# A MoE trunk on one core: a thirteenth weight piece outside the ring, pieces one slot down, and products that wait for half a quarter

## The chip, the cores and the metric

The kernel runs on one core of a Trainium2 chip. The metric is the device time of one execution in microseconds, the median of several. Engines: PE is TensorE, DVE is VectorE, ACT is ScalarE, POOL is GpSimd, SP is SyncE, whose queue issues all the DMAs here.

## The reference

One layer over 256 frames of width 2048, all fp32. What matters:

```
xn   = rms_norm(h);  proj = xn @ w_in + b_in                # 2048 -> 3584
y_a  = windowed attention with sinks;  y_b = spatial gating
merged = sig(..)*(y_a @ w_a) + sig(..)*(y_b @ w_b)          # gates: 2048 -> 4096
h    = h + merged @ w_out                                   # the dense stage ends here
xn2  = rms_norm(h)
group = top-1 of 4 groups; experts = top-2 of the 8 in it; combine weights
for e in 32 experts:                                        # FF = 256
    hid = silu(xn2 @ w_gate[e]) * (xn2 @ w_up[e])
    h  += (hid * combine[:, e]) @ w_down[e]
out  = rms_norm(h)
```

Each expert has 6 MB of weights (2 MB each of gate, up and down), 201 million bytes for all 32.

## The kernel before, in words

**Dense stage.** Up to about 551 us every dense weight goes through four raw buffers, is split into a high part by ACT and a low part by DVE, and is multiplied three times by PE (L1477 to L1479).

**Experts.** They are taken in eight quads of four. For each expert at most 32 tokens are gathered (`CAP = 32`), so four experts fill 128 columns. A quad has these steps on PE: `gather` multiplies the residual (stationary, one block of 128 channels) by a selection matrix and gives the transposed, selected activations `xe`, in four quarters of four channel blocks; the gate/up products (`gate_up_first` L1788 for quad 0, `gate_up` L1811 for the others) run as four column groups of 32 (`c`), the partial sums of which `fold_parts` (L1831) adds; `down_block` (L1845); `scatter` (L1942) adds the rows back. In the first quad the order is quarter by quarter: gather a quarter (L1889), DVE multiplies it by the norm gain in two halves (`half_quarter`, L1330), then all four experts' products with this quarter. Two quarters (0 and 1) are gathered from `tiles0`, a compact copy of the residual times its inverse root that ACT lays out (`lay_out`, L813), with the unscaled selection `hot`. Quarters 2 and 3 are gathered from the residual itself, whose channel blocks are strided, with `sel`, the scaled selection. The other quads gather as quarters 2 and 3 do (L1897).

**The ring.** Expert weights come as pieces of 1 MB, 24 for a quad: 16 of gate/up, 8 of down. Quad 0 has its gate/up pieces by quarter (`gate_up_at(0, j, k4) = 4*k4 + j`; gate and up halves, two transfers of 512 KB), the others by expert. The ring has 22 slots (`RING`), in 11 pairs of 16 KB per partition at scattered places (`pair_kb`); piece n sits in slot n % 22. From piece 48 on (`WIDE = 2`) up to the last gate/up pieces, a transfer is wide: one of 2 MB fills a pair, for two pieces, n even.

**What sets the order.** SP issues everything in one program order and waits before each transfer: `load_slot` is called for pieces 0 to 21 between the dense loads as their places become free (they overlap buffers of the dense stage), and then for all the others in order, each behind a wait for the piece that held its place:

```
gone = n + 1 - RING if is_wide(n) else n - RING
if is_down(gone):   wait d_used (first half of a down stage) or d_full (all of it)
else:               wait gu_used (gate/up pieces used so far)
```

`gate_up` adds 2 to `gu_used` for each half of an expert of quad 1; in wide quads 4 for each whole expert. `d_used` grows after the half with f = 0 of a down stage. Issues appear in the trace at L492 and L487 (gate and up pieces of quad 0 and of quads 1 and 7), L481 (down pieces), L476 and L472 (wide gate/up and wide down).

PE waits for a piece at its product, by the number of arrivals that its slot has had (`arrived`).

Of the kernel before, what the change touches and what calls it, by code (L numbers as in the profile page):

```python
# [32 lines left out]
P = 128  # L33
KB = 1024
CHUNK, HEAD, Q_PER_KV = 64, 64, 4
COLS = 512
# [8 lines left out]
WIDE = 2  # L45
LOWEST = -3.0e38
# [20 lines left out]
def build_trunk(nc, a, out):  # L67
# [27 lines left out]
    with ExitStack() as ctx:  # L95
# [37 lines left out]
        tiles0 = [at(f"tiles0{q}", kb, [P, 4, TT, P]) for q, kb in enumerate((184, 194.5))]  # L133
# [123 lines left out]
        g_in, gv_in, spatial_in, sink_in = (sem(n) for n in ("g_in", "gv_in", "spatial_in", "sink_in"))  # L257
# [96 lines left out]

        def arrived(n):

            return sum((16 - 16 * (m % 2) if is_wide(m) else 16) if m >= 4 * QUAD else 32
                       for m in range(n % RING, n + 1, RING))
# [43 lines left out]
        def _(sp):  # L402
# [35 lines left out]
            sp.dma_start(sink_row[:], wide(a["attn_sinks"])).then_inc(sink_in, 16)  # L438
# [3 lines left out]
            sp.dma_start(gv[:], wide(a["norm_v_g"])).then_inc(gv_in, 16)  # L442
# [19 lines left out]
            def load_slot(n):  # L462

                qd, m = divmod(n, PIECES)
                dst = slot[n % RING]
                if is_wide(n):
                    if n % 2:
                        return
                    home = (n % RING) // 2
                    if is_down(n):  # L470
                        to = bass.AP(ring, ring_at(pair_kb[home]), [[ring_row, P], [D, 2], [1, D]])
                        sp.dma_start(to, wd_wide_v[QUAD * qd + (m - 4 * QUAD) // 2, :, :, :]).then_inc(slot_in[n % RING], 16)  # L472
                    else:
                        src = (wg_v, wu_v)[gate_up_homes(qd, m // 4).index(pair_kb[home])]
                        to = bass.AP(ring, ring_at(pair_kb[home]), [[ring_row, P], [FF, KT], [1, FF]])
                        sp.dma_start(to, src[QUAD * qd + m // 4, :, :, :]).then_inc(slot_in[n % RING], 16)  # L476
                elif is_down(n):
                    u, v = divmod(m - 4 * QUAD, QUAD if qd < LAST else 2)
                    if qd < LAST:
                        src = wd_v[QUAD * qd + v, :, u, :]  # L480
                        sp.dma_start(dst, src).then_inc(slot_in[n % RING], 16)  # L481
                    else:
                        src = wd_v[QUAD * qd:QUAD * qd + QUAD, :, v, u * COLS:(u + 1) * COLS].rearrange("e p n -> p e n")
                        sp.dma_start(dst.rearrange("p (e n) -> p e n", e=QUAD), src).then_inc(slot_in[n % RING], 16)
                elif qd:
                    j, h, u = m // 4, m // 2 % 2, m % 2
                    sp.dma_start(dst.rearrange("p (k f) -> p k f", f=FF),  # L487
                                 (wg_v, wu_v)[u][QUAD * qd + j, :, 8 * h:8 * h + 8, :]).then_inc(slot_in[n % RING], 16)
                else:
                    k4, j = divmod(m, 4)  # L490
                    for h, w in enumerate((wg_v, wu_v)):
                        sp.dma_start(dst[:, h * KB:(h + 1) * KB].rearrange("p (k f) -> p k f", f=FF),  # L492
                                     w[QUAD * qd + j, :, 4 * k4:4 * k4 + 4, :]).then_inc(slot_in[n % RING], 16)
# [94 lines left out]
        def _(act):  # L588
# [221 lines left out]
            def lay_out(q):  # L810

                for t in range(TT):
                    act.activation(tiles0[q][:, :, t, :],  # L813
                                   resid[:, t, :].rearrange("p (d k) -> p k d", k=KT)[:, 4 * q:4 * q + 4, :],
                                   ACT.Copy, scale=rstd[:, 2 * TT + t:2 * TT + t + 1]).then_inc(tiles0_made, 1)
# [3 lines left out]
            lay_out(0)  # L819
            act.wait_ge(lg_full, TT + 1)  # L820
            lay_out(1)
# [135 lines left out]
        def _(dve):  # L957
# [79 lines left out]
            dve.wait_ge(sink_in, 16)  # L1037
# [91 lines left out]
            def rounds_v(n, r, first, last=False):  # L1129
# [9 lines left out]
                if first:  # L1139
                    inverse_mean(1, SGU_W)  # L1140
                    dve.wait_ge(gv_in, 16)
# [333 lines left out]
        def _(pe):  # L1475
# [304 lines left out]
            def gate_up_first(j, k4):  # L1780

                n = gate_up_at(0, j, k4)
                if j == 0:
                    pe.wait_ge(xe_by_dve, k4 + 1)
                pe.wait_ge(slot_in[n % RING], arrived(n))
                w = slot[n % RING].rearrange("p (u k f) -> p u k f", u=2, k=4)
                for c in range(4):
                    mm = pe.matmul(gu_bank(0, j)[c * CAP:(c + 1) * CAP, :], xe[:, 4 * k4 + c, j, :], w[:, :, c, :],  # L1788
                                   start=k4 == 0, stop=k4 == 3)
                mm.then_inc(gu_used, 1)  # L1790

            def gate_up(qd, j, h):
# [4 lines left out]
                if j == 0:  # L1797
                    pe.wait_ge(xe_by_dve, 2 * qd + h + 3)
                    pe.wait_ge(xe_by_act, 8 * (qd - 1) + 4 * h + 4)
                n = gate_up_at(qd, j, 2 * h)  # L1800
                if is_wide(n):
                    if h == 0:
                        pe.wait_ge(slot_in[n % RING], arrived(n))
                        pe.wait_ge(slot_in[(n + 2) % RING], arrived(n + 2))
                else:
                    pe.wait_ge(slot_in[n % RING], arrived(n))
                    pe.wait_ge(slot_in[(n + 1) % RING], arrived(n + 1))
                w = pair[n % RING // 2][:].rearrange("p u (k f) -> p u k f", f=FF)
                for i in range(8):
                    c = i % 4  # L1810
                    mm = pe.matmul(gu_bank(qd, j)[c * CAP:(c + 1) * CAP, :], xe[:, 8 * h + i, j, :],  # L1811
                                   wide_columns(qd, j, 8 * h + i) if is_wide(n) else w[:, :, i, :],
# [22 lines left out]
            def down_block(qd, f, b):  # L1835

                for e in range(QUAD):
# [3 lines left out]
                    elif qd == LAST:  # L1841
                        w = slot[down_at(qd, f, b) % RING][:, e * COLS:(e + 1) * COLS]
                    else:
                        w = slot[down_at(qd, f, e) % RING][:, b * COLS:(b + 1) * COLS]
# [6 lines left out]
            def down(qd):  # L1851
                pe.wait_ge(hid_made, QUAD * qd + QUAD)
                for f in range(2):
                    for e in range(QUAD):
                        n = down_at(qd, f, e)
                        if not is_wide(n):
                            pe.wait_ge(slot_in[n % RING], arrived(n))
                        elif f == 0:
                            pe.wait_ge(slot_in[(n + e) % RING], arrived(n + e))
# [7 lines left out]
            def gather(qd, quarters=range(KT // 4)):  # L1867

                for q in quarters:
                    if qd == 0 and q < 2:  # L1870
                        pe.wait_ge(tiles0_made, TT * q + TT)
# [5 lines left out]
                    if q == 2 and qd:  # L1877
                        pe.wait_ge(xe_by_dve, 2 * qd + 3)
# [49 lines left out]
            def scatter(qd, units):  # L1928
                for u in units:
# [8 lines left out]
                    elif u == 0:  # L1938
                        pe.wait_ge(xe_by_dve, 2 * qd + 6)
# [54 lines left out]
            for b in range(NC):  # L1994
                for f in range(2):
                    n = down_at(LAST, f, b)
                    pe.wait_ge(slot_in[n % RING], arrived(n))
# [61 lines left out]
```

## Time and profile before

| | |
|---|---|
| Time, median of 3 runs | 1005.11 us (1004.39 to 1005.2) |
| Profiled execution, its own time | 1004.42 us |
| Its span | 1002.7 us, so 1.7 us lie around it |
| PE busy | 958.0 us, 96% |
| DVE, ACT busy | 394.4 us (39%), 330.3 us (33%) |
| DMA | 310.15 MB, 309 GB/s over the span |
| Mean granted clock of PE | 0.982 |

PE is busy nearly throughout. The DMA is not: in the forty slices of the span its rate is between 160 and 280 GB/s in the dense stage, 386 GB/s in the slice that starts at 526 us, and 421 to 428 GB/s in nearly all of the slices from 577 us to 952 us. The matmul ends are modelled, and a busy PE with small column groups is not at its peak, so the two halves of the span have to be read apart.

### The profile page before, as it was taken

Reading aid. Unit: us, or ns where it says so; the run is one execution under the profiler, and the core shown is the slowest. Engines: PE = TensorE matmul, PEld = TensorE weight load, DVE = VectorE, ACT = ScalarE, POOL = GpSimd, SP = SyncE. Lnnn points to the kernel's source line nnn. Section 1 sums busy time; section 2 is a strip of 40 time slices with the busy share of each in tenths; the row PEclk is TensorE's granted clock in tenths of the full one; section 3 lists DMA queues with packets and bytes.
Section 4 is the critical chain, followed back from the end, with each engine's and each line's share of the span. In section 5 each row is a group of like instructions: output and inputs, shape, how many; then the busy total and the mean of one; then the engine's idle time right before and its main releaser. Section 6 shows DMA issues by size and latency. Waiting matters only on the chain.

```text
span 1002.7 us, 12663 instructions
## 1 busy us (share of the span) xinstructions
PE 958.0 (96%) x5156; PEld 672.4 (67%) x5156; DVE 394.4 (39%) x542; ACT 330.3 (33%) x477; POOL 2.7 (0%) x14
## 2 busy tenths in 40 slices
PE   8999999999999999999999999999999897988995
PEld 7888888788888888888788556646464542726341
DVE  5746666665455455556443412120303021120204
ACT  5435554654334333343334311111111110201123
POOL 1000000000000000000000000000000000000000
PEclk9999999999999999999999999999999998989998
DMA  9755445558666566575779999999999999999995
GB/s 322 262 187 193 161 176 199 166 178 268 211 223 234 190 240 205 195 261 197 280 259 386 387 421 422 428 427 427 427 427 427 428 428 426 427 427 428 425 400 197
DMA packets 83729, 310.15 MB, mean 309 GB/s; under 512 B 10408, under 2 KB 11488, under 8 KB 70368
## 3 DMA queue, kind: packets, MB, share of 16 engines
q1 hardware_dynamic: 83680, 309.45, 80.3%
q8 instruction: 36, 0.59, 0.2%
q14 instruction: 13, 0.11, 0.0%
HBM read 307.33 MB, written 2.10 MB: 309 GB/s over the span
## 4 chain that ended last, share of the span: by engine, by line
PE 84%; DMA 12%; ACT 2%; DVE 1%; issue 1%; DVEq 0%; SPq 0%; ACTq 0%
PE bank L1477 16%; PE bank L1479 16%; PE bank L1478 16%; PE bank L1897 9%; PE bank L1811 7%; DMA ring<-in_w_e_up 6%; PE bank L1845 5%; DMA ring<-in_w_e_down 4%; PE bank L1942 4%; PE bank L1831 2%; PE bank L1788 1%; DMA pair<-in_w_e_down 1%; PE bank L1889 1%; PE bank L1547 1%; PE bank L1555 1%; PE bank L1964 1%
## 5 line engine op out<-in xcount | busy, mean ns | idle before, releaser
L963 DVE TENSOR_TENSOR wlo<-raw,whi 128x2048 fp32r<-128x2048 f32 x91 | 208.4, 2291 | 194.4 <-ACT whi L594 194.2
L594 ACT ACTIVATE whi<-raw 128x2048 fp32r<-128x2048 f32 x91 | 174.4, 1917 | 249.8 <-PE bank L1479 245.4
L1477 PE MATMUL bank<-whi,actT_hi 128*128 128x512 f32 x576 | 227.2, 394 | 0.5 <-DVE wlo L963 0.5
L1479 PE MATMUL bank<-wlo,actT_hi 128*128 128x512 f32 x576 | 224.5, 390 | 0.0
L1478 PE MATMUL bank<-whi,actT_lo 128*128 128x512 f32 x576 | 224.3, 389 | 0.0
L1477 PEld LDWEIGHTS bank<-whi,actT_hi 128*128 128x128 f32 x576 | 108.1, 188 | 25.4 <-issue 1.4
L1479 PEld LDWEIGHTS bank<-wlo,actT_hi 128*128 128x128 f32 x576 | 108.1, 188 | 22.8
L1478 PEld LDWEIGHTS bank<-whi,actT_lo 128*128 128x128 f32 x576 | 108.2, 188 | 21.6
L1811 PE MATMUL bank<-ring,xe 128*32 128x512 f32 x736 | 96.2, 664 | 13.5 <-DMA ring<-in_w_e_up 10.2
L1897 PEld LDWEIGHTS bank<-sel,resid 128*128 128x128 f32 x448 | 98.8, 311 | 6.1 <-issue 6.1
L1897 PE MATMUL bank<-sel,resid 128*128 128x128 f32 x448 | 101.1, 384 | 0.0
L1387 DVE TENSOR_TENSOR resid<-bank,resid 128x512 f32<-128x512 f32 x64 | 44.3, 692 | 117.4 <-PE bank L1942 117.4
L843 ACT ACTIVATE gu_rows<-bank 128x512 f32<-128x512 f32 x32 | 19.1, 597 | 174.2 <-PE bank L1811 151.2
L1811 PEld LDWEIGHTS bank<-ring,xe 128*32 128x32 f32 x736 | 23.7, 116 | 70.2 <-issue 68.1
L1942 PE MATMUL bank<-out_rows,selT 128*128 128x512 f32 x128 | 63.2, 615 | 1.5 <-issue 0.8
L1379 DVE TENSOR_TENSOR hid<-bank,s_act 128x64 f32<-128x64 f32 x32 | 7.1, 224 | 125.3 <-ACT s_act L849 125.3
L1942 PEld LDWEIGHTS bank<-out_rows,selT 128*128 128x128 f32 x128 | 20.5, 188 | 44.1 <-issue 44.1
L1831 PEld LDWEIGHTS bank<-fold,gu_rows 128*128 128x128 f32 x256 | 31.5, 192 | 26.2 <-ACT gu_rows L843 21.8
L834 ACT ACTIVATE xe<-bank,gP 128x128 f32<-128x128 f32 x56 | 16.0, 368 | 92.2 <-PE bank L1897 92.2
L1342 DVE TENSOR_TENSOR xe<-bank,gP 128x512 f32<-128x512 f32 x14 | 9.7, 692 | 88.2 <-PE bank L1897 88.2
L1831 PE MATMUL bank<-fold,gu_rows 128*128 128x32 f32 x256 | 32.8, 273 | 9.3 <-ACT gu_rows L843 9.3
L1845 PE MATMUL bank<-ring,hid 128*32 128x512 f32 x320 | 35.4, 593 | 1.0 <-DMA ring<-in_w_e_down 1.0
(239 smaller groups left out, 772.3 us busy)
## 6 DMA issues: line engine op xcount, KB each, us to landing
ring<-in_w_e_up SPq DMA_DIRECT2D x23, 2048.0 KB, 33.2
ring<-in_w_e_gate SPq DMA_DIRECT2D x23, 2048.0 KB, 38.9
ring<-in_w_e_down SPq DMA_DIRECT2D x20, 2048.0 KB, 35.2
raw<-in_w_gate SPq DMA_DIRECT2D x64, 512.0 KB, 4.7
raw<-in_w_in SPq DMA_DIRECT2D x56, 512.0 KB, 4.8
pair<-in_w_e_down SPq DMA_DIRECT2D x24, 1024.0 KB, 14.2
raw<-in_w_out SPq DMA_DIRECT2D x32, 512.0 KB, 4.8
pair<-in_w_e_gate SPq DMA_DIRECT2D x10, 1024.0 KB, 13.7
```

What stands on the lines that cost most here:

```text
L594: return act.activation(whi[slot][:], src, ACT.Copy)
L843: act.activation(gu_rows[j % 2][:], gu_bank(qd, j)[:], ACT.Copy).then_inc(gu_out, 1)
L963: dve.tensor_tensor(wlo[s][:], raw[:, k, :], whi[s][:], ALU.subtract).then_inc(lo_made, 1)
L1387: dve.tensor_tensor(h, bank[dst][:], h, ALU.add).then_inc(added, 1)
L1477: pe.matmul(o, x_hi, w_hi, start=start, stop=False)
L1478: pe.matmul(o, x_lo, w_hi, start=False, stop=False)
L1479: return pe.matmul(o, x_hi, w_lo, start=False, stop=stop)
L1811: mm = pe.matmul(gu_bank(qd, j)[c * CAP:(c + 1) * CAP, :], xe[:, 8 * h + i, j, :], wide_columns(qd, j, 8 * h + i) if is_wide(n) else w[:, ...
L1831: mm = pe.matmul(gu_bank(qd, j)[:, f * CAP:(f + 1) * CAP], gu_rows[j % 2][:, f * P:(f + 1) * P], fold[:], start=True, stop=True)
L1845: mm = pe.matmul(bank[2 + b][e * CAP:(e + 1) * CAP, :], hid[:, e, f * CAP:(f + 1) * CAP], w, start=f == 0, stop=f == 1)
L1897: mm = pe.matmul(bank[6 + q % 2][:, h * P:(h + 1) * P], rows, sel[:, t, :, :].rearrange("p e s -> p (e s)"), start=t == 0, stop=t == TT - 1)
L1942: pe.matmul(bank[dst][:], selT[:, t * P:(t + 1) * P], out_rows[b][:], start=True, stop=True).then_inc(scat_full, 1)
```

## The change

It has two parts.

**The spare piece and the places.** Piece 12 (quad 0, last quarter, first expert) gets a home of its own outside the ring, `spare`, at 184 KB and 194.5 KB: there lay the two compact tiles of quarters 0 and 1. It is issued behind the first 22 ring loads, when the router's sums are done. Only one compact tile is left, at 84 KB, over the upper half of `xe`; quarter 1 is gathered from the residual with `sel`. Pieces 13 to 47 take the place n - 1, later ones n as before (`place_of`); `held_before` looks up which piece a transfer has to wait for; the pair of a gate/up load can now be two slots that are not neighbours, so products address them through the `ring` tensor with the lower place first.

**The half-quarter wait.** DVE now signals after each half (`xe_by_dve` grows by 8 instead of 4 in quad 0), and the first expert's product waits for the first half before column group 0 and for the second before column group 2.

Two semaphores are merged (`sink_in` and `gv_in` into `rows_in`).

```diff
+SPARE = 12
-        tiles0 = [at(f"tiles0{q}", kb, [P, 4, TT, P]) for q, kb in enumerate((184, 194.5))]
+        tiles0 = at("tiles0", 84, [P, 4, TT, P])
+        spare = at("spare", 184, [P, 4 * FF + 21 * P])
...
+        def place_of(n):
+            return (n - 1 if SPARE < n < WIDE * PIECES else n) % RING
+        def place_kb(n):
+            return pair_kb[place_of(n) // 2] + 8 * (place_of(n) % 2)
+        def held_before(n):
+            return max((m for m in range(n) if m != SPARE and place_of(m) == place_of(n)), default=-1)
...
-                    j, h, u = m // 4, m // 2 % 2, m % 2
-                    sp.dma_start(dst.rearrange("p (k f) -> p k f", f=FF),
+                    j, h = m // 4, m // 2 % 2
+                    u = int(place_kb(n) > place_kb(n + 1 - 2 * (n % 2)))
+                    sp.dma_start(bass.AP(ring, ring_at(place_kb(n)), [[ring_row, P], [FF, 8], [1, FF]]),
...
-            for k, n in enumerate((17, 12, 13, 10)):
+            for k, n in enumerate((18, 13, 14, 10)):
                 if k == 3:
                     await_used(sp, DENSE - 3)
-                    load_slot(18)
                     load_slot(19)
+                    load_slot(20)
                 sp.wait_ge(lo_made, DENSE_RAW + DENSE - ROUND + k + 1)
                 load_slot(n)
             await_used(sp, DENSE - 2)
-            load_slot(14)
             load_slot(15)
+            load_slot(16)
             await_used(sp, DENSE - 1)
-            for n in (16, 20, 21):
+            for n in (17, 21, 22):
                 load_slot(n)
+            sp.wait_ge(ssq_made, 3 * TT)
+            sp.wait_ge(lg_full, TT + 1)
+            load_slot(SPARE)
-            for n in range(RING, PIECES * NQ):
+            for n in range(RING + 1, PIECES * NQ):
                 if is_wide(n) and n % 2:
                     continue
-                gone = n + 1 - RING if is_wide(n) else n - RING
+                gone = max(held_before(n), held_before(n + 1)) if is_wide(n) else held_before(n)
...
             act.wait_ge(rstd_made, 3 * TT)
-            lay_out(0)
-            act.wait_ge(lg_full, TT + 1)
-            lay_out(1)
+            lay_out()
...
-                    half_quarter(q, 0)
+                    half_quarter(q, 0).then_inc(xe_by_dve, 1)
...
                 if j == 0:
-                    pe.wait_ge(xe_by_dve, k4 + 1)
+                    pe.wait_ge(xe_by_dve, 2 * k4 + 1)
...
                 for c in range(4):
-                    mm = pe.matmul(gu_bank(0, j)[c * CAP:(c + 1) * CAP, :], xe[:, 4 * k4 + c, j, :], w[:, :, c, :],
+                    if j == 0 and c == 2:
+                        pe.wait_ge(xe_by_dve, 2 * k4 + 2)
+                    mm = pe.matmul(...)     # the same, from spare for piece 12
...
-                    if qd == 0 and q < 2:
-                        pe.wait_ge(tiles0_made, TT * q + TT)
+                    if qd == 0 and q == 0:
+                        pe.wait_ge(tiles0_made, TT)
                     else:
                         pe.wait_ge(sel_made, qd + 3)
...
-                        rows_of = tiles0[q] if q < 2 else resid.rearrange("p t (d k) -> p k t d", k=KT)[:, 4 * q:4 * q + 4, :, :]
-                        to = hot if q < 2 else sel
+                        rows_of = tiles0 if q == 0 else resid.rearrange("p t (d k) -> p k t d", k=KT)[:, 4 * q:4 * q + 4, :, :]
+                        to = hot if q == 0 else sel
```

The other edits replace `slot[n % RING]` by `slot[place_of(n)]` and add 4 to the later thresholds of `xe_by_dve`.

## Rows read from the trace of the kernel before

**Rows 1.** Stretches: times, busy us (count) of each engine, then PEclk, DMA share, GB/s.

```profile
564.00:590.00 26.00, 24.45 (x184) 15.35 (x177) 4.64 (x17) 2.64 (x7) 0.00 (x0) 1.00 1.01 422
...
660.00:760.00 100.00, 97.07 (x628) 52.96 (x624) 17.82 (x34) 16.47 (x42) 0.00 (x0) 1.00 1.01 427
760.00:960.00 200.00, 181.01 (x1075) 93.40 (x1065) 33.04 (x62) 30.10 (x74) 0.00 (x0) 0.95 1.01 427
```

**Rows 2.** Waits of PE from 664 us: us in total, times, longest.

```profile
PE bank L1811 <- DMA ring<-in_w_e_up: 10.2, 4, 3.5
...
PE bank L1811 <- DMA ring<-in_w_e_gate: 3.3, 1, 3.3
```

**Rows 3.** The same columns as rows 1, single microseconds.

```profile
561.00:562.00 1.00, 0.94 (x12) 0.35 (x16) 0.86 (x7) 0.23 (x2) 0.00 (x0) 1.00 0.55 229
562.00:563.00 1.00, 1.00 (x16) 0.33 (x12) 0.33 (x3) 0.00 (x0) 0.00 (x0) 1.00 0.09 25
563.00:564.00 1.00, 1.00 (x12) 0.26 (x8) 0.00 (x0) 0.00 (x0) 0.00 (x0) 1.00 0.71 147
564.00:565.00 1.00, 1.00 (x11) 0.38 (x4) 0.00 (x0) 0.00 (x0) 0.00 (x0) 1.00 0.94 393
```

**Rows 4.** SP's issues in order: start us, us, line, transfer, count.

```profile
562.18 1.36 SPq L481 DMA_DIRECT2D pair<-in_w_e_down  x2
...
596.80 0.33 SPq L487 DMA_DIRECT2D pair<-in_w_e_gate  x1
...
620.65 0.80 SPq L481 DMA_DIRECT2D pair<-in_w_e_down  x2
622.37 0.33 SPq L476 DMA_DIRECT2D ring<-in_w_e_up  x1
629.17 0.33 SPq L476 DMA_DIRECT2D ring<-in_w_e_gate  x1
...
641.62 0.33 SPq L476 DMA_DIRECT2D ring<-in_w_e_up  x1
660.25 0.33 SPq L476 DMA_DIRECT2D ring<-in_w_e_gate  x1
```

**Rows 5.** The same columns as rows 1, from the hole to three issues.

```profile
562.20:620.60 58.40, 55.79 (x362) 34.85 (x358) 10.50 (x30) 7.80 (x21) 0.00 (x0) 0.97 0.99 411
...
562.20:629.20 67.00, 64.38 (x412) 38.23 (x408) 14.25 (x37) 9.00 (x24) 0.00 (x0) 0.97 1.00 413
...
562.20:660.20 98.00, 93.94 (x612) 58.43 (x608) 16.31 (x42) 13.65 (x38) 0.00 (x0) 0.98 1.00 417
```

**Rows 6.** The chain that ended last, in order: start us, us, what.

```profile
564.70 2.00 PE bank L1889 x16
...
567.20 3.64 PE bank L1788 x32
570.84 3.70 PE bank L1889 x16
...
591.41 8.77 PE bank L1845 x64
...
656.62 7.00 PE bank L1845 x64
```

**Rows 7.** PE's forms at L1889: ns min/median/max, first and last start, shape.

```profile
L1889 PEld LDWEIGHTS bank<-hot,tiles x32: 186/192/192, 558.5 to 566.3; 128*128 128x128 f32 x32
...
L1889 PEld LDWEIGHTS bank<-sel,resid x32: 292/311/313, 570.8 to 581.9; 128*128 128x128 f32 x32
```

**Rows 8.** The same columns as rows 1, around the half-speed stretch.

```profile
591.50:594.90 3.40, 3.40 (x20) 0.89 (x24) 0.61 (x2) 0.00 (x0) 0.00 (x0) 0.51 1.02 424
588.10:591.50 3.40, 2.83 (x29) 2.72 (x32) 1.17 (x7) 1.62 (x6) 0.00 (x0) 1.00 1.02 424
```

**Rows 9.** Instructions in order: start us, us, engine, line, [idle before].

```profile
553.29 0.39 PE L1739 MATMUL bank<-both,lgT 128*128 128x40 f32 x2
...
985.33 1.06 PE L1845 MATMUL bank<-pair,hid 128*32 128x512 f32 x8 [0.58 <-DMA pair<-in_w_e_down]
```

More of the change, by code:

```diff
@@ L256, in build_trunk @@
         x_in = [sem(f"x_in{n}") for n in range(4)]
-        g_in, gv_in, spatial_in, sink_in = (sem(n) for n in ("g_in", "gv_in", "spatial_in", "sink_in"))
+        g_in, rows_in, spatial_in, spare_in = (sem(n) for n in ("g_in", "rows_in", "spatial_in", "spare_in"))
         first_in, first_hi, first_lo = sem("first_in"), sem("first_hi"), sem("first_lo")
@@ L353, in is_wide, with spare_part @@
             return WIDE * PIECES <= n < PIECES * LAST + 4 * (QUAD - 1)
+        def place_of(n):
[4 more added lines that the diff above has]
+            return max((m for m in range(n) if m != SPARE and place_of(m) == place_of(n)), default=-1)
         def arrived(n):
             return sum((16 - 16 * (m % 2) if is_wide(m) else 16) if m >= 4 * QUAD else 32
-                       for m in range(n % RING, n + 1, RING))
+                       for m in range(n + 1) if m != SPARE and place_of(m) == place_of(n))
+        def spare_part(u, c, n):
+            return bass.AP(spare, 21 * P * u + c * FF, [[4 * FF + 21 * P, P], [1, n * FF]])
         def ring_at(kb):
@@ L437, in _ @@
             sp.dma_start(bs8[:], a["b_spatial"][0]).then_inc(spatial_in, 16)
-            sp.dma_start(sink_row[:], wide(a["attn_sinks"])).then_inc(sink_in, 16)
+            sp.dma_start(sink_row[:], wide(a["attn_sinks"])).then_inc(rows_in, 16)
             with sp.Fori(1, A1 + A2) as c:
@@ L441, in _ @@
                 load_bias(bias_a, b_in_v[:, c, :], bias_a_in, acc_free, c)
-            sp.dma_start(gv[:], wide(a["norm_v_g"])).then_inc(gv_in, 16)
+            sp.dma_start(gv[:], wide(a["norm_v_g"])).then_inc(rows_in, 16)
             def load_c(n, extra=None):
@@ L464, in load_slot @@
                 qd, m = divmod(n, PIECES)
-                dst = slot[n % RING]
+                dst = slot[place_of(n)]
                 if is_wide(n):
@@ L491, in load_slot @@
                     for h, w in enumerate((wg_v, wu_v)):
-                        sp.dma_start(dst[:, h * KB:(h + 1) * KB].rearrange("p (k f) -> p k f", f=FF),
-                                     w[QUAD * qd + j, :, 4 * k4:4 * k4 + 4, :]).then_inc(slot_in[n % RING], 16)
+                        to = spare_part(h, 0, 4) if n == SPARE else dst[:, h * KB:(h + 1) * KB]
+                        sp.dma_start(to.rearrange("p (k f) -> p k f", f=FF),
+                                     w[QUAD * qd + j, :, 4 * k4:4 * k4 + 4, :]).then_inc(spare_in if n == SPARE else slot_in[place_of(n)], 16)
             for n in range(1, NC):
@@ L808, in _, with lay_out @@
             root_of_sum(2)
-            def lay_out(q):
+            def lay_out():
                 for t in range(TT):
-                    act.activation(tiles0[q][:, :, t, :],
-                                   resid[:, t, :].rearrange("p (d k) -> p k d", k=KT)[:, 4 * q:4 * q + 4, :],
+                    act.activation(tiles0[:, :, t, :],
+                                   resid[:, t, :].rearrange("p (d k) -> p k d", k=KT)[:, 0:4, :],
                                    ACT.Copy, scale=rstd[:, 2 * TT + t:2 * TT + t + 1]).then_inc(tiles0_made, 1)
@@ L1036, in _ @@
             dve.tensor_copy(bsT[:], bank[6][:, 0:SG]).then_inc(wspT_made, 1)
-            dve.wait_ge(sink_in, 16)
+            dve.wait_ge(rows_in, 16)
             for i in range(2):
@@ L1140, in rounds_v @@
                     inverse_mean(1, SGU_W)
-                    dve.wait_ge(gv_in, 16)
+                    dve.wait_ge(rows_in, 32)
                     for t in range(TT):
@@ L1783, in gate_up_first @@
                 if j == 0:
-                    pe.wait_ge(xe_by_dve, k4 + 1)
-                pe.wait_ge(slot_in[n % RING], arrived(n))
-                w = slot[n % RING].rearrange("p (u k f) -> p u k f", u=2, k=4)
+                    pe.wait_ge(xe_by_dve, 2 * k4 + 1)
+                if n == SPARE:
+                    pe.wait_ge(spare_in, 32)
+                else:
+                    pe.wait_ge(slot_in[place_of(n)], arrived(n))
+                w = slot[place_of(n)].rearrange("p (u k f) -> p u k f", u=2, k=4)
                 for c in range(4):
-                    mm = pe.matmul(gu_bank(0, j)[c * CAP:(c + 1) * CAP, :], xe[:, 4 * k4 + c, j, :], w[:, :, c, :],
+                    if j == 0 and c == 2:
+                        pe.wait_ge(xe_by_dve, 2 * k4 + 2)
+                    mm = pe.matmul(gu_bank(0, j)[c * CAP:(c + 1) * CAP, :], xe[:, 4 * k4 + c, j, :],
+                                   bass.AP(spare, c * FF, [[4 * FF + 21 * P, P], [21 * P, 2], [1, FF]]) if n == SPARE else w[:, :, c, :],
                                    start=k4 == 0, stop=k4 == 3)
@@ L1802, in gate_up @@
                     if h == 0:
-                        pe.wait_ge(slot_in[n % RING], arrived(n))
-                        pe.wait_ge(slot_in[(n + 2) % RING], arrived(n + 2))
-                else:
-                    pe.wait_ge(slot_in[n % RING], arrived(n))
-                    pe.wait_ge(slot_in[(n + 1) % RING], arrived(n + 1))
-                w = pair[n % RING // 2][:].rearrange("p u (k f) -> p u k f", f=FF)
+                        pe.wait_ge(slot_in[place_of(n)], arrived(n))
+                        pe.wait_ge(slot_in[place_of(n + 2)], arrived(n + 2))
+                else:
+                    pe.wait_ge(slot_in[place_of(n)], arrived(n))
+                    pe.wait_ge(slot_in[place_of(n + 1)], arrived(n + 1))
+                low, high = sorted(ring_at(place_kb(n + u)) for u in range(2))
                 for i in range(8):
@@ L1811, in gate_up @@
                     mm = pe.matmul(gu_bank(qd, j)[c * CAP:(c + 1) * CAP, :], xe[:, 8 * h + i, j, :],
-                                   wide_columns(qd, j, 8 * h + i) if is_wide(n) else w[:, :, i, :],
+                                   wide_columns(qd, j, 8 * h + i) if is_wide(n) else bass.AP(ring, low + i * FF, [[ring_row, P], [high - low, 2], [1, FF]]),
                                    start=h == 0 and i < 4, stop=h == 1 and i >= 4)
@@ L1841, in down_block @@
                     elif qd == LAST:
-                        w = slot[down_at(qd, f, b) % RING][:, e * COLS:(e + 1) * COLS]
+                        w = slot[place_of(down_at(qd, f, b))][:, e * COLS:(e + 1) * COLS]
                     else:
-                        w = slot[down_at(qd, f, e) % RING][:, b * COLS:(b + 1) * COLS]
+                        w = slot[place_of(down_at(qd, f, e))][:, b * COLS:(b + 1) * COLS]
                     mm = pe.matmul(bank[2 + b][e * CAP:(e + 1) * CAP, :], hid[:, e, f * CAP:(f + 1) * CAP], w,
@@ L1877, in gather @@
                     if q == 2 and qd:
-                        pe.wait_ge(xe_by_dve, 2 * qd + 3)
+                        pe.wait_ge(xe_by_dve, 2 * qd + 7)
                     if q == 3 and qd:
@@ L1938, in scatter @@
                     elif u == 0:
-                        pe.wait_ge(xe_by_dve, 2 * qd + 6)
+                        pe.wait_ge(xe_by_dve, 2 * qd + 10)
                     else:
@@ L1996, in _ @@
                     n = down_at(LAST, f, b)
-                    pe.wait_ge(slot_in[n % RING], arrived(n))
+                    pe.wait_ge(slot_in[place_of(n)], arrived(n))
                     if f == 0:
```

16 lines of the change are left out of this document (8 added, 8 removed).

## The prediction

> **What bounds the kernel now.** First the stages of the DMA [rows 1]. From 564 us to 960 us the 16 DMA engines are busy throughout and move 422 to 427 GB/s, whatever TensorE does; TensorE has idle time in the same stretches, and later it waits for weights [rows 2]: 10.2 us for up and 3.3 us for gate weights. So behind 564 us the expert weights are the bound. A piece is 1 MB (1.0486 million bytes); at 427 GB/s it takes 2.455 us. Every microsecond in which the DMA has nothing to do behind the dense stage is added to the end, and no later work makes it good.
>
> Next the places where it has nothing to do. There is one [rows 3]: between 561 and 565 us it moves 229, 25, 147 and 393 GB/s. Against 427 that is 198 + 402 + 280 + 34 = 914 kB, 2.1 us. The queue's own issues [rows 4] say why: slots 0 to 21 are filled ahead, and piece 22 is issued only at 562.18 us, when the first product has read piece 0. The same rows give the price of a restart: from the issue at 562.18 to 565 us, 2.82 us x 427 = 1204 kB could have moved and 21 + 147 + 393 = 561 kB did. An issue into an empty queue costs 643 kB, 1.5 us, on top of its lateness.
>
> Third, how far the queue is ahead of its releases later. Pieces done = 22 + (bytes moved since 562.2 us)/1.0486 MB [rows 5]:
> - at 620.6 us: 411 x 58.4 = 24.0 MB, 44.9 pieces done; 46 were issued, and 46 and 47 come at 620.65 [rows 4].
> - at 629.2 us: 413 x 67.0 = 27.7 MB, 48.4 done, so piece 47 was finished at 628.2. The transfer 48/49 had been issued at 622.37, 5.8 us before it was needed.
> - at 660.2 us: 417 x 98.0 = 40.9 MB, 61.0 done. Piece 59 was finished at 657.8, and 62 were issued (60/61 at 641.62). The next one, 62/63, comes at 660.25 with 1.0 piece, 2.5 us, of cover. That is enough for the 1.5 us of a restart, and [rows 1] show no dip, but only just.
>
> So the kernel before sits on a ring whose margin at 660 us is about one slot. What the change does to the number of slots there decides.
>
> **The slots, read from the code.** Piece n is issued when the piece that last held its place is used. Before, that is n - 22, and for a 2 MB transfer (from n = 48) the later of its two, n - 21. After: pieces 23 to 34 wait for n - 23 (one earlier); 35 to 47 for n - 22 as before, since the spare place is used once; and from 48 on the places are n mod 22 again, while 27 to 47 sit one place lower. Transfer 48/49 now needs the places of 27 and 28, not of 26 and 27; one place (it held 26) lies empty until piece 69. So 48 waits for 28, 50 for 30, and so on to 58 for 38; 60 waits for 40 instead of 39; 64 for 44, 66 for 46. From 68 on both are equal. Converted into the events of [rows 4, 6]:
> - 48: was the first expert of the second quad (622.37), becomes the first half of the second expert (629.17, where 50 is issued now).
> - 50 to 58: each one half expert later. With 48 issued there is always 2 MB in the queue, so these cost nothing.
> - 60: piece 39 is a gate/up piece (641.62); piece 40 is a down piece, and waits for half of the second quad's down stage, 660.25. That is 18.6 us later.
>
> **TensorE's delay, d.** The first quad is a chain of TensorE and short DVE steps [rows 6]. The second quarter is now gathered with `sel` from the strided residual rows, as the third is: 3.70 us instead of 2.00 [rows 6, 7] (311 ns for a weight load against 192), so +1.7 us. Nothing hides it; the product behind it waits. The half-quarter wait lets two of the four column groups of the first expert start up to 0.5 us earlier (the gap between gather and product, 567.20 less 564.70 + 2.00 [rows 6]). The other two wait as before, each group has its own run of passes, and the quarter ends with the last of them, so I take 0. The bounds are the whole gap gained four times, -2.0 us, and one more pass of the first expert lost each time (3.64/8 = 0.45 us), +1.8 us. The removed `lay_out(1)` is work on ScalarE behind which only the weights' exponentials wait, off the chain: 0. The merged semaphores (`rows_in`) and the address arithmetic: 0, with nothing queued behind them that is late. So d = +1.7 us for every release from the second quarter of the first quad on; between 564 and 660 us no DMA wait on TensorE's side can absorb it.
>
> **The sum.** (1) The spare load. SP issues it when the last router sum is done, about 553.7 us [rows 9], while the queue is still full, in 2 transfers of 512 KB; nothing is queued behind it before 562.18. It fills the hole: -2.1 us of DMA time. Bounds: 0 if it came late, -2.1. (2) Pieces 27 to 45: with the hole filled each is still issued ahead of its need by more than the 1.5 us of a restart (a piece is needed at 563.7 + 2.455 (n - 22) - 2.1: the tightest, 38, at 600.9, and is issued at 596.80 + 1.7 = 598.5): 0. (3) At 620.6 us now 44.9 + 0.9 = 45.8 of 46 pieces are done and 46 is issued at 620.65 + 1.7 = 622.4: the queue is empty for about 1 us before it restarts. The gain of (1) is largely gone here. (4) 47 is then done near 629, and 48 comes at 629.17 + 1.7 = 630.9, running at full rate from 632.4, against 628.2 before: 4.2 us behind the kernel before. (5) 48 to 59 take 12 x 2.455 = 29.5 us, to 661.9. 60 comes at 660.25 + 1.7 = 661.95 and is at rate from 663.45, against 657.8: 5.65 us behind. (6) 62 follows at once, 64 at the end of the down stage (656.62 + 7.00 us [rows 6], 3.4 us later); 4 MB of cover. From here TensorE is 1.7 us late and the DMA 5.65, so each later release has 4 us more margin than today, and the DMA stays full to the end. The last transfers and the 17 us behind them (the last down product starts at 985.33 when its weights land [rows 9]) move by the same 5.65 us.
>
> Neither (1) nor (4) enters the result: the end is set by the issue of piece 60 alone, 4.0 us + d. This profiled execution took 1004.42 us, so 1010.1; the median of the three runs (1005.11) lies 0.7 us higher, 1010.8. I say 1010.5.
>
> **A rule against a row: the clock.** [Rows 8] have one stretch, 591.5 to 594.9 us, at a granted clock of 0.51 (1.2 GHz, half of 2.4); before it TensorE was folding, with waits between short products (2.83 us busy of 3.4). The down stage of that quad took 8.77 us, the next one 7.00 [rows 6]: 1.77 us lost inside the chain that gives d. The Trainium skill, "TensorE: Matmul & The Clock Gate", section "What's actually happening", says that what the clock gate watches runs freely and is not aligned to a kernel, so which stretch is caught can differ when work is shifted. As a mechanism of this kernel: moved by 1.7 us, the low stretch may miss the down stage (d = -0.1) or catch a second one (d = +3.5).
>
> **The rivals.**
> - *Smaller delay* (chance 0.15): the half-speed stretch falls outside the down stage, or the half-quarter start pays in full. d = -0.1 to -0.3, the end +3.8 us: about 1008.6. For it: the stretch is one in the first quad and sits right behind the stage that is shifted. Against: the fold stage itself is unchanged.
> - *Larger delay* (0.08): a second half-speed stretch, or the split costs a pass per quarter. d = 3.5, +7.5 us: 1012.3.
> - *A clean gain* (0.10), the other side: the filled hole is the only DMA effect, -2.1 us, 1002.7. It needs the queue to keep work past 620 us in spite of the later releases. It decides at the issue of transfer 60: were it within 2.5 us of today's 657.8 us (issued by about 656), the sum would be at most +0; the rows put it at 662. What would make it true is that I have misread which piece frees the place, or that 48 and 60 are released by another event.
> - *No change* (0.05): the DMA catches up. It would have to move the last 330 us 1.7% faster, 434 instead of 427 GB/s. [Rows 1] show 427 with a deep queue (660 to 760) and 427 later. The Trainium skill, "DMA: Bandwidth & Descriptors", section "Where 436 GB/s comes from", puts the port ceiling at 435; by that figure the loss could just be made good (about 1004), but no stage here shows it. It also says that the HBM side binds near 358, which these rows contradict.
> - *The change does not do what it says* (in the first case): the spare piece lands late and the hole stays. The end is still set by transfer 60, so the time is the same.
>
> **How the numbers follow.** Forecast 0.60, its own range 1009 to 1012; with smaller (0.15) and larger (0.08) delay 0.83, from 1008 to 1012.7. The bottom goes to 1006.8 for a cheaper restart (if the 1.5 us were hidden at transfer 60 and d = -0.1, the end is 660.15 - 657.8 = +2.4 us, 1007.2). The measurement can tell 0.2%, 2 us, from no change. Slower by over 0.2%: 0.60 + 0.15 + 0.08 and 0.02 for unnamed cases, 0.85; same 0.05; faster 0.10.
>
> **What would show it.** In the profile after: no dip at 562 us but dips at about 621, 629 and 661 us in the DMA's rate; the issue of the first 2 MB transfer one half expert later, the seventh one together with the down weights behind the down stage; the second quarter's gather at 3.7 us; DMA stages behind 665 us at 427 GB/s, shifted by 5 to 6 us; more waiting of TensorE for weights. Wrong if the rate at 655 to 665 us shows no dip, if d is under 0, or if the time is below 1006.8.

## The result and the profile after

The changed kernel takes 1009.36 us (median of 5, 1008.07 to 1009.91) against 1005.11 us before (5 runs, 1004.26 to 1006.66): ratio 1.0040, 95% interval 1.0029 to 1.0052, so 2.9 to 5.2 us slower. The profiled execution took 1009.82 us with a span of 1008.0 us, 5.3 us over the one before.

The DMA by stages, in the columns of [rows 1]. Before, the same stretches had 377, 422, 429, 426 and 427 GB/s:

```profile
553.00:572.00 19.00, 18.81 (x126) 12.97 (x128) 7.33 (x39) 6.18 (x12) 0.00 (x0) 1.00 1.01 416
610.00:627.00 17.00, 16.50 (x76) 9.27 (x75) 5.17 (x8) 3.25 (x10) 0.00 (x0) 1.00 0.91 366
627.00:640.00 13.00, 11.57 (x97) 5.36 (x100) 2.59 (x6) 2.03 (x5) 0.00 (x0) 1.00 0.78 308
656.00:672.00 16.00, 15.98 (x108) 6.46 (x112) 3.10 (x5) 3.53 (x8) 0.00 (x0) 1.00 0.94 380
672.00:955.00 283.00, 257.26 (x1565) 138.63 (x1558) 47.48 (x90) 42.33 (x108) 0.00 (x0) 0.96 1.01 428
```

What to see here: one hole in the DMA's rate is filled and three are opened. In microseconds of a full DMA (length x (427 - rate)/427), with before in brackets: 0.5 (2.2), 2.4 (0.2), 3.6 (-0.1), 1.8 (0.0). The first row gains 1.7, the next three lose 7.7; the sum is 6.0, against 5.3 us in the span. Behind 672 us the rate is full again, 428 against 427 GB/s; 1 GB/s more over these 283 us is 0.7 us, which is about the difference between the 6.0 and the 5.3.

Single microseconds, same columns, inside the three holes:

```profile
622.00:623.00 1.00, 1.00 (x16) 0.37 (x12) 0.00 (x0) 0.00 (x0) 0.00 (x0) 1.00 0.20 82
623.00:624.00 1.00, 1.00 (x16) 0.13 (x4) 0.00 (x0) 0.00 (x0) 0.00 (x0) 1.00 0.85 139
629.00:630.00 1.00, 1.00 (x11) 0.31 (x13) 0.66 (x3) 0.61 (x2) 0.00 (x0) 1.00 0.14 57
630.00:631.00 1.00, 1.00 (x16) 0.33 (x12) 0.32 (x1) 0.00 (x0) 0.00 (x0) 1.00 0.03 8
631.00:632.00 1.00, 1.00 (x16) 0.32 (x12) 0.00 (x0) 0.00 (x0) 0.00 (x0) 1.00 0.00 0
662.00:663.00 1.00, 1.00 (x16) 0.39 (x12) 0.00 (x0) 0.00 (x0) 0.00 (x0) 1.00 0.27 98
663.00:664.00 1.00, 1.00 (x16) 0.26 (x8) 0.00 (x0) 0.62 (x2) 0.00 (x0) 1.00 1.09 229
```

SP's issues, in the columns of [rows 4]:

```profile
554.25 0.33 SPq L512 DMA_DIRECT2D spare<-in_w_e_gate  x1
...
562.63 0.33 SPq L499 DMA_DIRECT2D pair<-in_w_e_down  x1
...
631.18 0.33 SPq L494 DMA_DIRECT2D ring<-in_w_e_up  x1
632.89 0.33 SPq L494 DMA_DIRECT2D ring<-in_w_e_gate  x1
...
643.62 0.33 SPq L494 DMA_DIRECT2D ring<-in_w_e_gate  x1
662.25 0.33 SPq L494 DMA_DIRECT2D ring<-in_w_e_up  x1
662.62 1.49 SPq L494 DMA_DIRECT2D ring<-in_w_e_gate  x1
```

Against [rows 4]: the spare piece goes out at 554.25. Transfer 48/49 comes at 631.18 instead of 622.37. The last issue before the down stage is now 58/59 (643.62), and 60/61 comes at 662.25 with 62/63 at its heels.

The chain of waits in the first quad, in the columns of [rows 6]:

```profile
565.17 3.69 PE bank L1916 x16
568.86 4.14 PE bank L1814 x32
...
593.54 8.64 PE bank L1872 x64
...
658.62 7.00 PE bank L1872 x64
```

The second quarter's gather takes 3.69 us (2.00 before). The product shows 4.14 us where 3.64 stood with 0.50 of waiting ahead of it. The second quad's down stage starts at 658.62 instead of 656.62 [rows 6], 2.0 us later.

### The profile page after: what moved, and what is told of

Same layout as the page of the kernel before. It is cut to its first block, busy times and chain, and to the rows that moved or that the text cites. A ratio compares the mean times of both kernels' runs of the same rounds, so it can differ in the third digit from the quotient of the medians.

```text
span 1008.0 us, 12662 instructions
## 1 busy us (share of the span) xinstructions
PE 962.5 (95%) x5156; PEld 678.6 (67%) x5156; DVE 394.3 (39%) x542; ACT 328.0 (33%) x475; POOL 2.7 (0%) x14
## 4 chain that ended last, share of the span: by engine, by line
PE 83%; DMA 14%; ACT 2%; DVE 1%; issue 1%; DVEq 0%; SPq 0%; ACTq 0%
PE bank L1498 16%; PE bank L1499 16%; PE bank L1500 15%; DMA ring<-in_w_e_down 9%; PE bank L1838 7%; PE bank L1924 7%; PE bank L1872 5%; PE bank L1969 4%; DMA ring<-in_w_e_up 3%; PE bank L1858 2%; PE bank L1814 2%; DMA pair<-in_w_e_down 1%; PE bank L1916 1%; PE bank L1568 1%; PE bank L1576 1%; PE bank L1991 1%
## 5 line engine op out<-in xcount | busy, mean ns | idle before, releaser
L1838 PE MATMUL bank<-ring,xe 128*32 128x512 f32 x896 | 114.8, 653 | 16.8 <-DMA ring<-in_w_e_up 11.2
L1838 PEld LDWEIGHTS bank<-ring,xe 128*32 128x32 f32 x896 | 28.6, 115 | 83.8 <-issue 83.2
```

## The experiments

Times are medians, compared with executions of the kernel before on the same chip. "Lost" is again microseconds of a full DMA, and "cover" is the work that the queue still has when a transfer is issued. First, one wait of the kernel before, moved.

**late60.**
```diff
                 gone = n + 1 - RING if is_wide(n) else n - RING
+                gone += n == 60
```


> The kernel before, with one wait moved: the 2 MB transfer of pieces 60/61 waits for piece 40 (half of the second quad's down stage) instead of piece 39. Nothing else. Theory of the slots: piece 59 is done at 657.8 us, the transfer is issued at 660.25 and is at rate 1.5 us later, so +4.0 us (span 1006.7), with one hole in the DMA's rate at 658 to 662 us and the one at 562 us unchanged. Rival (TensorE's later first quad sets the end): TensorE isn't touched here, so 0.

Measured: 1008.35 against 1005.0, ratio 1.0036 (1.0024 to 1.0048): +2.4 to +4.8 us; span 1005.4. Its issues (columns of rows 4) and its stage at 660 us (columns of rows 1):

```profile
639.92 0.33 SPq L476 DMA_DIRECT2D ring<-in_w_e_gate  x1
660.26 0.33 SPq L476 DMA_DIRECT2D ring<-in_w_e_up  x1
```
```profile
656.00:672.00 16.00, 15.98 (x109) 5.08 (x109) 3.10 (x5) 4.13 (x9) 0.00 (x0) 1.00 0.80 324
```

16 x (427 - 324)/427 = 3.9 us, where 4.0 were forecast. One late transfer makes most of the loss of the change (3.4 of 4.3 us by the medians), with TensorE untouched. The rival (0) is out.

Two things don't fit the forecast to the microsecond. The span grew by 2.7 us, not 4.0: the last down product starts at 988.35 instead of 985.33. The rate falls below 300 GB/s at 987 us instead of 983, 4 us later, but is under 20 GB/s from 990 instead of 987, so about 1 us is recovered in the very last transfers; why is not shown. And the six times are 1007.1 to 1007.3 (three) and 1009.4 to 1010.1 (three), with the median in the gap between; the profiled execution is of the lower group.

**late48.** `gone += n == 48`.


> The kernel before, with one wait moved: the transfer of pieces 48/49 waits for piece 28 instead of 27. Theory of the slots: issued at 629.17 instead of 622.37 us, piece 47 done at 628.2, so +1.0 + 1.5 = +2.5 us (span 1005.2), a hole at 628 to 631 us, and none at 660 us, since 60/61 is still issued at 641.6. Rival: 0, because 5.8 us of cover were there and only 6.8 us are taken.

Measured: 1007.46, ratio 1.0014 (1.0005 to 1.0023): +0.5 to +2.3 us; 2.5 were expected. The eleven times fall into two groups, 1004.9 to 1005.9 and 1007.5 to 1008.0. The profiled execution is of the later group: its issue came at 631.27 instead of 629.17, because TensorE was 2.1 us late there, and the stage 627 to 640 us lost 3.1 us (326 GB/s). At 656 to 672 us the rate is 426: no second hole.

```profile
589.85 3.08 PE bank L1832 x16
```

Of the 2.1 us, 0.8 come from the dense stage (its last load is issued at 551.69 instead of 550.87), and 1.25 from this fold, which took 1.83 us before: from 590.0 to 596.8 us the granted clock was 0.51. The hole is real; its size depends on the execution (below).

**late48_66.** `gone += 48 <= n <= 66`.


> The kernel before, with all the waits of the wide transfers from 48 to 66 one piece later, as the change has them; no spare piece, TensorE's first quad as before. Theory of the slots: the holes do not add up, the issue of 60 alone sets the end: +4.0 us as with 60 alone (span 1006.7), with holes at 629 and 661 us. Rival (each hole adds): 2.5 + 4.0 = +6.5 us.

Measured: 1007.87, ratio 1.0033 (1.0020 to 1.0046), not more than late60. The holes do not add up; adding (6.5 us) is out. What the DMA loses at 629 us it does not lose again at 660 us: piece 59 is then done later, and the gap to the issue of 60 is shorter. The profiled execution had a surprise, its span was only 1004.5. Its issues and its down stage in the chain:

```profile
627.47 0.33 SPq L476 DMA_DIRECT2D ring<-in_w_e_up  x1
...
658.55 0.33 SPq L476 DMA_DIRECT2D ring<-in_w_e_up  x1
```
```profile
591.40 7.07 PE bank L1846 x64
```

The down stage of the first quad took 7.07 us instead of 8.77 [rows 6]: no half-speed stretch there, everything behind it 1.7 us earlier, and 60/61 issued at 658.55. So 48/49, too, was out early, at 627.47 where before has 629.17 for the same step, and the two stages lost only 0.7 us (403 GB/s from 627 to 640) and 1.6 us (384 GB/s from 656 to 672).

**strided.** The kernel before with `rows_of` and `to` for quarter 1 as for quarters 2 and 3, and without `lay_out(1)`.


> The kernel before, with the second quarter gathered from the residual (and its compact tile left out), nothing else. Theory of the slots: TensorE is 1.7 us later from the first quad on, but the queue's cover hides most of it: at 622.4 us for piece 46 the cover is 0.9 us against a restart of 1.5, +0.6 us, and at 662 us for 62/63 another 0.1 to 0.2: in all +0.7 us (span 1003.4). Rival (TensorE's lateness goes to the end): +1.7 us.

Measured: 1006.12, ratio 1.0014 (1.0005 to 1.0023): +0.5 to +2.3 us. The interval holds the 0.7 and also the rival's 1.7, so the time doesn't decide. The profiled execution speaks for the cover, but it is the fastest of the eleven (1004.75). Transfer 62/63 was issued at 661.84, 1.6 us late. The DMA lost 0.4 us more than before from 610 to 627 (413 GB/s) and 0.6 more from 656 to 672 (409 GB/s), 1.0 together; the last down product starts 0.6 us later (985.89), and the span is 1002.9, 0.2 over before.

Next, the changed kernel with one thing undone.

**ring.** Pieces 26 to 39 go back to the places they had before the change, piece 40 goes into the place that lies empty and is issued ahead of 37, and 41 to 47 stay as in the change:
```diff
         def place_of(n):
-            return (n - 1 if SPARE < n < WIDE * PIECES else n) % RING
+            if n == 40:
+                return 3
+            return (n - 1 if SPARE < n < 26 or 40 < n < WIDE * PIECES else n) % RING
...
-            for n in range(RING + 1, PIECES * NQ):
+            for n in (*range(RING + 1, 37), 40, 37, 38, 39, *range(41, PIECES * NQ)):
```


> The changed kernel with other places for pieces 26 to 47, so that wide transfers 48 to 66 wait for the same events as before the change (27, 29, ... 39, then 42, 44, 46); the spare piece, the strided second quarter and the half-quarter wait stay. Theory of the slots: 48 and 60 are in time again, the hole at 621 us stays (45.8 of 46 pieces done, 46 issued 1.7 us later than before), so +0.7 us against before, 1005.8; 4 to 5 us under the change. Rival (TensorE's lateness or the spare transfer sets the end): no difference to the change, 1009 to 1010.

Measured: 1006.99 against 1004.98, ratio 1.0016 (1.0008 to 1.0025): +0.8 to +2.5 us. Against the same executions of before, the change with the full wait (next) had 1.0047. The hole at 629 us is gone (428 GB/s from 627 to 640), the one at 621 us stays (372 from 610 to 627), both as forecast; the loss is 1 us larger than forecast. The trace shows where:

```profile
656.00:672.00 16.00, 15.98 (x107) 6.91 (x110) 3.52 (x6) 3.53 (x8) 0.00 (x0) 1.00 0.98 397
```

Here 1.1 us are lost that the forecast did not have. Transfer 62/63 went out at 662.82 instead of 660.25, 2.6 us late (0.9 of it from the dense stage, whose last load was issued at 551.78), and its cover of 2.5 us was gone. So the places cost about 3 of the 4.7 us. The rest is TensorE's delay less what the spare piece gained; this run does not separate the two.

**fullwait.** The first expert waits for the whole quarter again (`2 * k4 + 2`, and no wait at c = 2).


> The changed kernel with the first expert's product waiting for the whole quarter again. If the column groups are independent, the quarter's end does not move: 0 us, and the four quarters take 3.7 + 3.6 + 0.5 us each as now. Rival: the half-quarter wait gains up to 0.5 us per quarter, and this kernel is up to 2 us slower than the change.

Measured: 1010.15, ratio 1.0047 (1.0034 to 1.0060), the change in its own comparison 1.0040 (1.0029 to 1.0052). The intervals overlap; the chain is sharper:

```profile
561.56 3.64 PE bank L1812 x32
565.20 3.70 PE bank L1914 x16
```

From the first gather (559.02) to the second it takes 6.18 us; with the half-quarter wait it is 565.17 - 559.00 = 6.17. The start of the product moves, the end of the quarter doesn't. 0, as assumed.

**compact.** The second quarter in two compact tiles of 2 KB: at 82 KB, where `xe` is written only after this half is gathered, and at 202 KB (`selT`, `hid`), not used until the folds.
```diff
+        tiles1 = [at(f"tiles1{h}", kb, [P, 2, TT, P]) for h, kb in enumerate((82, 202))]
...
-                        to = hot if q == 0 else sel
+                        to = hot if q < 2 else sel
```


> The changed kernel with the second quarter in two compact tiles of 2 KB (at 82 and 202 KB) and gathered with the unscaled selection again; places as in the change. Theory: the end is the issue of piece 60 (4.0 us + d); d falls by 1.7 us, so 1.7 us under the change and +4.0 us against before (1009.1 with the median of before, span 1006.3). Rival (the lateness of the first quad is the cause): back to before, 1005.

Measured: 1009.29, ratio 1.0035 (1.0025 to 1.0045): +2.5 to +4.5 us. It holds the +4.0, and "back to before" is out: with TensorE's added work gone, the loss stays. But it is not 1.7 us under the change (1009.36). The twelve times form two groups, 1005.8 to 1006.4 (three) and 1008.2 to 1010.2 (nine). The profiled execution is of the second. Its chain and the clock (columns of rows 6 and 8):

```profile
589.13 2.89 PE bank L1866 x16
...
592.57 8.98 PE bank L1880 x64
```
```profile
589.60:596.40 6.80, 6.23 (x33) 3.25 (x35) 1.38 (x6) 0.72 (x3) 0.00 (x0) 0.50 1.02 423
```

6.8 us at 1.2 GHz: the fold takes 2.89 us instead of 1.83, the down stage 8.98 instead of 7.07. Of the 1.7 us that the compact tiles gave, the fold and the down stage took back 1.4 against the change (2.89 and 8.98 against 1.83 and 8.64), and 60/61 was issued at 661.63, 0.6 us before the change's.

Each execution also has its mean granted clock over the span. In kernel compact it is 0.985 in the three of the lower group and 0.978 to 0.984 in the nine of the other; in late48 0.985 in the five of the lower group and 0.982 to 0.984 in the six of the other. So the mean clock separates the groups in every execution of these two kernels, if narrowly; only a trace shows in which stage it fell.

**late_spare.** `load_slot(SPARE)` behind piece 26.


> The changed kernel with the spare piece issued behind piece 26, at 565 us, instead of before the hole. Theory: the hole at 562 us comes back, the one at 621 us goes, and the end does not move: 0 us against the change, since only the issue of 60 counts. Rival (the filled hole is a gain inside the result): +2.1 us.

Measured: 1010.45, ratio 1.0049 (1.0036 to 1.0062). The hole at 562 us is back (369 GB/s from 553 to 572, against 416), and the time differs from the change's by 0.9 us with overlapping intervals, so the medians alone do not exclude the rival's 2.1. The trace is sharper: 60/61 was issued at 663.30, 1.05 us after the change's, and the span is 0.6 us longer. The clock accounts for that lateness: the fold and the down stage took 2.56 and 9.33 us against 1.83 and 8.64. The hole at 621 us, which was forecast to go, only shrank (395 GB/s from 610 to 627, 1.3 us lost). In these two traces, filling the hole gave the change nothing that reached its end.

**compact_clock.** Kernel compact, and behind each fold of the first quad
```diff
+                    pe.matmul(bank[5][:, 0:2 * P], ident[:], xe[:, 0:2, :, :].rearrange("p k e s -> p (k e s)"), start=True, stop=True)
```


> Kernel compact with one product of 256 columns, whose result nobody reads, behind each of the four folds of the first quad. In kernel compact the times fall into two groups, 1005.8 to 1006.4 and 1008.2 to 1010.2, and its profiled execution had 6.8 us at a granted clock of 0.5 there (fold 2.89 instead of 1.83 us, down 8.98 instead of 7.07). Theory (the half-speed stretch behind the folds sets d): the stretch is gone or rarer, the down stage takes 7.0 us, the products cost 1.1 us, and all the times lie in one group at 1007 to 1008.5. Rival (the two groups come from elsewhere, the DMA or the dense stage): both groups stay, each 1 us later.

Measured: 1007.82, ratio 1.0026 (1.0016 to 1.0035). One group, 1006.8 to 1008.6. Three of the four products are in the chain, with 0.51 us each. The chain:

```profile
591.38 0.82 PE bank L1866 x8
...
592.76 7.07 PE bank L1880 x64
```

No half-speed stretch; more work, and a median 1.5 us lower than compact's, though the intervals overlap. That fits the clock as the cause of the two groups, in the trace of one execution and in the spread of ten.

**Versions that could beat both.** Kernel both is compact and ring together. Kernel early_half also moves one call:
```diff
                 gather(1)
+                gate_up(1, 0, 0)
                 scatter(0, range(4))
...
-                for h in range(2):
+                for h in range(qd == 1, 2):
                     gate_up(qd, 0, h)
```
and early_clock is early_half with the four products of compact_clock.

> The changed kernel with both repairs: compact second quarter, and places by which the wide transfers wait as before the change. Theory: TensorE is as early as before, the hole at 562 us is filled (-2.1 us); at 620.65 us 45.8 of 46 pieces are done, cover 0.5 us against a restart of 1.5, so 1.0 us is given back: -1.1 us against before, about 1004.0. Rival: full gain -2.1 us, or none.

> As both, and the first half of the second quad's first expert runs before the first four scatters, so that pieces 24 and 25 are used about 4 us earlier and ScalarE's last gathered quarter is hidden. Theory: 46 and 47 are issued at about 616 us with 4 us of cover, the hole at 621 us goes, and at 660 us the cover is 0.5 us plus what TensorE gained (1.1 us), about a restart: the full -2.1 us against before, about 1003.0. Rival: the hole moves to 660 us, and the gain stays at 1 us.

> Kernel early_half with the same four products. Theory: the stretch at half speed is gone, TensorE is 0.7 to 2.5 us earlier at 660 us than in early_half's profiled execution (which had 6.8 us of half speed), the remaining loss there (1.6 us) shrinks, and the time falls to 1002.5 to 1003.0, with less spread. Rival: the products only cost their 1.1 us, and it is 0 to 1 us slower than early_half (1003.4).

Measured: both 1005.4 against 1005.17, ratio 0.9991 (0.9980 to 1.0002), an interval that holds the -1.1 us of the forecast and no change as well. Its times form two groups, 1002.8 to 1003.8 (five) and 1005.4 to 1006.8 (six), which here the mean clocks do not tell apart (0.983 to 0.986 and 0.981 to 0.985). The profiled execution is of the later group, with 6.8 us of half speed, and lost 2.2 us at 621 us (371 GB/s from 610 to 627) and 0.9 at 660 (402 GB/s).

early_half 1003.39, ratio 0.9980 (0.9971 to 0.9989): 1.1 to 2.9 us faster than before, with -2.1 forecast. Its interval overlaps that of both, so what the moved call alone is worth is not shown by the times.

early_clock 1003.6 against 1005.0, ratio 0.9986 (0.9977 to 0.9995): no better, where 1002.5 to 1003.0 was forecast; the time is the rival's, 0 to 1 us over early_half. Its trace has no half-speed stretch in the first quad, and 0.7 us are lost at 660 us (409 GB/s). The stages of early_half at 610 and 656 us:

```profile
610.00:627.00 17.00, 16.97 (x75) 9.07 (x75) 5.82 (x9) 2.60 (x7) 0.00 (x0) 1.00 1.02 423
...
656.00:672.00 16.00, 15.98 (x112) 5.60 (x111) 3.10 (x5) 3.53 (x8) 0.00 (x0) 1.00 0.96 386
```

The hole at 621 us is gone (46/47 go out at 617.6). At 660 us 1.5 us are still lost; this execution had 6.8 us of half speed in the first quad.

## Why the prediction was right

Its own steps, one by one:

- **The end is set by transfer 60 alone.** Seven executions in which the queue ran empty before it, with other holes, other TensorE work and other spare loads, keep the distance from its issue to the end of the span:

| kernel | issue of 60/61 | span | difference |
|---|---|---|---|
| after | 662.25 | 1008.0 | 345.8 |
| late60 | 660.26 | 1005.4 | 345.1 |
| late48_66 | 658.55 | 1004.5 | 346.0 |
| fullwait | 662.46 | 1008.4 | 345.9 |
| compact | 661.63 | 1007.5 | 345.9 |
| late_spare | 663.30 | 1008.6 | 345.3 |
| compact_clock | 659.91 | 1005.3 | 345.4 |

The issue hangs on a fixed step of TensorE's chain, so a constant distance alone could also mean that TensorE sets the end. The kernels where this step releases 62/63, and 60/61 is long out, tell the two apart: from the same step to the end it is 342.4 us in before (660.25), 341.1 in strided (661.84) and 341.4 in ring (662.82). And late60 has the step where before has it, at 660.26, with 2.7 us more behind it.

- **The price of a restart, 1.5 us.** In the 5 us from the issue, late60 moved 298 GB/s and the change 301, 285 and 298 at its three restarts: 5 x (427 - rate)/427 = 1.5 to 1.7 us.
- **The holes.** Forecast at 621, 629 and 661 us and none at 562: all four right. Forecast lateness at 660 us 5.65 us; the last down product starts at 990.96 instead of 985.33 [rows 9], 5.63 us later. That it is so near is partly luck: the issue came 0.3 us after the forecast 661.95, so the same sum with the measured issue gives 5.95, while the span moved by 5.3. The gain of the spare load, which the sum leaves out of the end, was 1.7 us instead of 2.1.
- **d = +1.7 us.** The gather is right to 0.01 us, the half-quarter wait at 0 is right. Transfer 60 came 2.0 us late: the dense stage of that execution ended 0.5 us later (the last dense wait at 551.36 instead of 550.87), and its down stage was 0.1 us shorter.
- **The clock.** It was carried as a rival with a chance of 0.23, as if the three cases belonged to three worlds. They come from execution to execution of the same work: before, late48 and late48_66 have the same TensorE program, and their traces have 3.4 us at half speed, 6.8 and none. In all, the stretch is missing in late48_66, compact_clock and early_clock, 3.4 us long in before, after, late60, strided, ring and fullwait, and 6.8 us in compact, late48, late_spare, both and early_half. The Trainium skill ("TensorE: Matmul & The Clock Gate", section "What's actually happening") says that what the gate watches runs freely and does not start anew with the kernel; these traces agree.
- **The median.** Profile against profile the loss was +5.3 us, median against median +4.25, where 5.65 was the sum. The profiled execution of before (1004.42) is among its fast ones, that of after (1009.82) among its slow ones. So the sum's mechanism holds in the profiles, and the forecast of 1010.5 lay 1.1 us over the median. That the clock makes this difference is likely but not shown: the five mean clocks of after do not order its times (1008.07 at 0.985, 1009.82 at 0.984, 1009.36 at 0.981).
- **A catch-up of the DMA** (0.05): 428 GB/s from 672 to 955 us against 427, worth at most 0.7 us. The 434 that it needed did not come.

TensorE only waits more, as forecast: for up and gate weights 11.2 and 5.7 us against 10.2 and 3.3 [rows 2].

```profile
PE bank L1838 <- DMA ring<-in_w_e_up: 11.2, 4, 4.0
...
PE bank L1838 <- DMA ring<-in_w_e_gate: 5.7, 2, 4.1
```

Open: how often each course of the clock comes, and what else makes groups. One execution of a kernel has a trace, the others a time and a mean clock, which tells the groups apart in compact and late48 and not in kernel both.

## What to carry to other kernels

In a stage bound by the DMA, write down for each transfer when its place comes free and when the queue would run dry, and subtract: here a hole filled early was worth nothing, since a later transfer was short of cover, and only the latest restart counted. A buffer used once outside a ring shifts the ring; look where the shift ends. Here the paired places began one place off the single ones, and one place lay empty from the use of piece 26 to the load of piece 69. Where two runs of one kernel differ by the size of the effect, profile both groups before explaining a difference between kernels.

## What the runs showed of the hardware

Around a stage of short matmuls (2.83 us busy of 3.4, [rows 8]) the traces have 0, 3.4 or 6.8 us at 1.2 GHz. The stretch of 3.4 us begins behind the folds, that of 6.8 us already in them (589.6 us in compact). Of the twelve traces of kernels without more work there, one had none (late48_66); of the two with four more products of 256 columns there (compact_clock, early_clock), both had none. From compact to compact_clock the spread of the times fell from 4.4 us (twelve runs) to 1.8 us (ten); from early_half (2.0 us) to early_clock (1.8) it hardly did.

An issue into an empty queue cost 1.5 to 1.7 us of DMA time each time, for transfers of 1 and of 2 MB (from 285 to 301 GB/s over the 5 us behind it in the change and late60; the 1 MB case is the one before, [rows 3]). Where the queue was already empty, a later step on TensorE reached the end: the change has 60/61 issued 2.0 us after late60 and a span 2.6 us longer. Where it still had cover, part of it did: in the profiled execution of strided, 1.6 us later, the DMA lost 1.0 us more and the span grew by 0.2.
